# Both expert tables in one gather per slot, with the gate applied in groups of four and the sums made by diagonal matmuls

### What is the reference?

```python
PEER_KEYS, PEER_HEADS, PEER_TOPK, PEER_BLOCK = 128, 8, 16, 128   # D_MODEL 1024, SEQ 512, DEPTH 2
...
def peer_ffn(h, wq, subkeys, u_tab, v_tab):
    """PEER: 8 retrieval heads, product keys (2 x 128 sub-keys), top-16 single-neuron experts per head."""
    B, S, D = h.shape
    T = B * S
    hf = h.reshape(T, D)
    q = (hf @ wq).reshape(T, PEER_HEADS, 2, PEER_DKEY // 2)
    scores = jnp.einsum('thjd,hjkd->thjk', q, subkeys).astype(jnp.float32)
    top_s, top_i = lax.top_k(scores, PEER_TOPK)
    cand = top_s[:, :, 0, :, None] + top_s[:, :, 1, None, :]
    best_s, best_c = lax.top_k(cand.reshape(T, PEER_HEADS, PEER_TOPK * PEER_TOPK), PEER_TOPK)
    i1 = jnp.take_along_axis(top_i[:, :, 0], best_c // PEER_TOPK, axis=-1)
    i2 = jnp.take_along_axis(top_i[:, :, 1], best_c % PEER_TOPK, axis=-1)
    nblk = T // PEER_BLOCK
    experts = (i1 * PEER_KEYS + i2).reshape(nblk, PEER_BLOCK, PEER_HEADS * PEER_TOPK)
    gates = jax.nn.softmax(best_s, axis=-1).reshape(nblk, PEER_BLOCK, PEER_HEADS * PEER_TOPK)
    xb = hf.reshape(nblk, PEER_BLOCK, D)

    def block(args):
        xt, et, gt = args
        act = jax.nn.gelu(jnp.einsum('td,tkd->tk', xt, u_tab[et]).astype(jnp.float32))
        return jnp.einsum('tk,tkd->td', gt * act, v_tab[et].astype(jnp.float32))

    out = lax.map(block, (xb, experts, gates))
    return out.reshape(B, S, D)
```

### What was edited?

The two tables are joined before the launch into one, `peer_uv`, with rows of 8 KB (`u` then `v`). One gather per slot brings both halves into one of ten buffers (eight in a tile of their own, two in parts of `MOD`). VectorE takes the dots from the first half. After four slots a short chain computes the four gates (Square and Exp on ScalarE, the rest on VectorE), ScalarE makes four 128x128 diagonals, and PE multiplies each with the buffer's second half, two matmuls of 512 columns, adding up in PSUM. A buffer is free after its matmuls. The next tile's router is cut into single operations, which VectorE puts between the dots, two at a time. The loops of the stage are unrolled within a layer.

```diff
-RING = 16
+RING = 10
+GROUP = 4
+DIAGS = 8
...
+        def route(dve, t, scratch):
+
+            EQ, CA, B2, B2f, EX = scratch
+            done = 0 if t == 1 else route_ops[t - 1]
+            n = done
+
+            def step(ins):
+                nonlocal n
+                n += 1
+                ins.then_inc(route_step, 1)
+
+            def top16(values):
+                for half in range(2):
+                    at = slice(8 * half, 8 * half + 8)
+                    step(dve.max(pick_top[:, at], values))
+                    yield "op"
+                    dve.wait_ge(route_step, n)
+                    step(dve.max_index(pick_at[:, at], pick_top[:, at], values))
+                    yield "op"
+                    if half == 0:
+                        dve.wait_ge(route_step, n)
+                        step(dve.match_replace(values, pick_top[:, at], values, LOWEST))
+                        yield "op"
+                        dve.wait_ge(route_step, n)
+
+            for j in range(2 * PH):
+                if n > done:
+                    dve.wait_ge(route_step, n)
+                step(dve.tensor_copy(pick[:, :], SC[:, t, j, :]))
+                yield "op"
+                dve.wait_ge(route_step, n)
+                yield from top16(pick[:, :])
+                dve.wait_ge(route_step, n)
+                step(dve.tensor_copy(T1[:, j, :], pick_top[:, :]))
+                yield "op"
+                step(dve.tensor_copy(I1f[:, j, :], pick_at[:, :]))
+                yield "op"
+            for h in range(PH):
+                dve.wait_ge(route_step, n)
+                step(dve.tensor_tensor(CA.rearrange("p (x y) -> p x y", x=TOPK),
+                                       T1[:, 2 * h, :].unsqueeze(2).to_broadcast([P, TOPK, TOPK]),
+                                       T1[:, 2 * h + 1, :].unsqueeze(1).to_broadcast([P, TOPK, TOPK]), ALU.add))
+                yield "op"
+                dve.wait_ge(route_step, n)
+                yield from top16(CA)
+                dve.wait_ge(route_step, n)
+                step(dve.tensor_copy(B1[:, h, :], pick_top[:, :]))
+                yield "op"
+                step(dve.tensor_copy(BC[:, h, :], pick_at[:, :]))
+                yield "op"
+            gate = GATE[:, t, :].rearrange("p (h s) -> p h s", h=PH)
+            bc = BC[:, :, :].rearrange("p h s -> p (h s)")
+            dve.wait_ge(route_step, n)
+            dve.tensor_tensor(gate, B1[:, :, :], B1[:, :, 0:1].to_broadcast([P, PH, TOPK]),
+                              ALU.subtract).then_inc(g_in, 1)
+            yield "gates"
+            step(dve.tensor_scalar(B2[:, 0, :], bc, 4, None, ALU.logical_shift_right))
+            yield "op"
+            step(dve.tensor_scalar(B2[:, 1, :], bc, 15, None, ALU.bitwise_and))
+            yield "op"
+            dve.wait_ge(route_step, n)
+            step(dve.tensor_copy(B2f[:, :, :], B2[:, :, :]))
+            yield "op"
+            i4 = I1f[:, :, :].rearrange("p (h j) k -> p h j k", j=2)
+            eq4 = EQ.rearrange("p (h s) k -> p h s k", h=PH)
+            for i in range(2):
+                dve.wait_ge(route_step, n)
+                step(dve.tensor_tensor(EQ, B2f[:, i, :].unsqueeze(2).to_broadcast([P, SLOTS, TOPK]),
+                                       lst[:, :].unsqueeze(1).to_broadcast([P, SLOTS, TOPK]), ALU.is_equal))
+                yield "wide"
+                dve.wait_ge(route_step, n)
+                step(dve.tensor_tensor(eq4, eq4, i4[:, :, i, :].unsqueeze(2).to_broadcast([P, PH, TOPK, TOPK]),
+                                       ALU.mult))
+                yield "wide"
+                dve.wait_ge(route_step, n)
+                step(dve.tensor_reduce(EX[:, i, :], EQ, AX.X, ALU.add))
+                yield "wide"
+            dve.wait_ge(route_step, n)
+            step(dve.scalar_tensor_tensor(EX[:, 0, :], EX[:, 0, :], float(KEYS), EX[:, 1, :], ALU.mult, ALU.add))
+            yield "op"
+            dve.wait_ge(route_step, n)
+            dve.tensor_scalar(IDX[:, t, :], EX[:, 0, :], loff[:, 0:1], None, ALU.add).then_inc(idx_done, 1)
+            yield "experts"
+            dve.wait_ge(g_exp, t + 1)
+            step(dve.tensor_reduce(SU[:, :], gate, AX.X, ALU.add))
+            yield "op"
+            dve.wait_ge(route_step, n)
+            step(dve.reciprocal(SU[:, :], SU[:, :]))
+            yield "op"
+            dve.wait_ge(route_step, n)
+            step(dve.tensor_tensor(gate, gate, SU[:, :].unsqueeze(2).to_broadcast([P, PH, TOPK]), ALU.mult))
+            route_ops[t] = n
+            yield "op"
+
...
-        rows = sb("rows_ring", [P, RING, D])
...
+        rows = sb("rows_ring", [P, RING - 2, 2 * D])
+        ring = [rows[:, b, :] for b in range(RING - 2)] + \
+            [MOD[:, 2 * b:2 * b + 2, :].rearrange("p s d -> p (s d)") for b in range(2)]
+        DIAG = sb("DIAG", [P, DIAGS, P])
+        Y = sb("Y", [P, 2, SLOTS])
+        SQ, Z, E, G_, W = (sb(f"v_{s}", [P, 2, GROUP]) for s in ("sq", "z", "e", "g", "w"))
+        tab = a["peer_uv"].rearrange("l e d -> (l e) d")
+        GROUPS_ = SLOTS // GROUP
 
         with nc.Block() as block:
+            @block.gpsimd
+            def _(pool):
+                for n in range(T * SLOTS):
+                    t, s = divmod(n, SLOTS)
+                    if s == 0:
+                        pool.wait_ge(idx_done, t + 1)
+                    if n >= RING:
+                        pool.wait_ge(summed, n - RING + 1)
+                    pool.indirect_dma_start(
+                        out=ring[n % RING], out_offset=None, in_=tab,
+                        in_offset=bass.IndirectOffsetOnAxis(ap=IDX[:, t, s:s + 1], axis=0)).then_inc(ring_in[n % RING], 16)
+
             @block.scalar
             def _(act):
-                def stage_u(t, g, half):
...
+                for g in range(T * GROUPS_):
+                    t, gt = divmod(g, GROUPS_)
+                    act.wait_ge(dotted, GROUP * (g + 1))
+                    act.activation(SQ[:, g % 2, :], Y[:, t % 2, gt * GROUP:(gt + 1) * GROUP], ACT.Square)\
+                        .then_inc(squared, 1)
+                    act.wait_ge(shaped, g + 1)
+                    act.activation(E[:, g % 2, :], Z[:, g % 2, :], ACT.Exp).then_inc(exped, 1)
+                    act.wait_ge(weighed, g + 1)
+                    for q in range(GROUP):
+                        n = g * GROUP + q
+                        if n >= DIAGS:
+                            act.wait_ge(summed, n - DIAGS + 1)
+                        act.activation(DIAG[:, n % DIAGS, :], eye[:, :], ACT.Copy, scale=W[:, g % 2, q:q + 1])\
+                            .then_inc(diag_in, 1)
+                    if gt == GROUPS_ - 4 and t + 1 < T:
+                        act.wait_ge(g_in, t + 2)
+                        act.activation(GATE[:, t + 1, :], GATE[:, t + 1, :], ACT.Exp).then_inc(g_exp, 1)
 
             @block.tensor
             def _(pe):
-                for t in range(T):
+                for n in range(T * SLOTS):
+                    t, s = divmod(n, SLOTS)
                     bank = 2 * (t % 2)
-                    pe.wait_ge(idx_done, t + 1)
...
+                    if s == 0 and t >= 2:
+                        pe.wait_ge(out_step, t - 1)
+                    pe.wait_ge(diag_in, n + 1)
+                    for c in range(2):
+                        mm = pe.matmul(PS[:, bank + c, :], DIAG[:, n % DIAGS, :],
+                                       ring[n % RING][:, D + c * 512:D + (c + 1) * 512],
+                                       start=(s == 0), stop=(s == SLOTS - 1), skip_group_check=True)
+                    mm.then_inc(summed, 1)
 
             @block.vector
             def _(dve):
-                link.eng = dve
...
+                work, made, seen = None, 0, ""
+
+                def pull(k):
+                    nonlocal work, made, seen
+                    for _ in range(k):
+                        if work is not None:
+                            seen = next(work, None)
+                            if seen is None:
+                                work = None
+                            made += 1
+
+                steps = 0
+
+                def finish(t):
+                    sums = PS[:, 2 * (t % 2):2 * (t % 2) + 2, :].rearrange("p b c -> p (b c)")
+                    dve.wait_ge(summed, SLOTS * (t + 1))
+                    link(dve.tensor_tensor(sums, sums, MOD[:, 5, :], ALU.mult))
+                    link(dve.tensor_tensor(X[:, t, :], X[:, t, :], sums, ALU.add), out_step)
+
+                for g in range(T * GROUPS_):
+                    t, gt = divmod(g, GROUPS_)
+                    p = g % 2
+                    if gt == 0 and t + 1 < T:
+                        work = route(dve, t + 1, later)
+                    for q in range(GROUP):
+                        n = g * GROUP + q
+                        s = n % SLOTS
+                        uses = (T * SLOTS - n % RING + RING - 1) // RING
```

(96 more changed lines are left out.)

### What does the profiler show before the change?

One profiled execution on the slowest core, in us unless ns is written; L12 is line 12 of the kernel. 1 busy time (PEld: TensorE's weight loads), 2 busy tenths in 40 slices (PEclk: granted clock), 3 DMA queues, 4 the chain that ended last, 5 costly groups with the idle time before them and its releaser, 6 DMA issues. The chain is left out here.

```text
span 4563.4 us, 34280 instructions
## 1 busy us (share of the span) xinstructions
PE 1967.8 (43%) x8946; PEld 986.6 (22%) x8946; DVE 2549.3 (56%) x5624; ACT 358.7 (8%) x906; POOL 2255.7 (49%) x2116
## 2 busy tenths in 40 slices
PE   4875777503402502402457939683042043034034
PEld 2454545300000100100123727362010000000000
DVE  2086533788487388384012854337973874874830
ACT  0022221100000000000001123210000000000000
POOL 0040000277777777777601200003777777777775
PEclk7977598856756656856878865887576576567567
DMA  4141014399999999999932400144999999999998
GB/s 146 64 121 49 1 47 139 113 365 409 389 361 385 402 354 410 405 356 409 369 139 62 129 12 1 46 157 167 403 409 366 360 399 371 360 390 390 368 409 335
DMA packets 391322, 1205.71 MB, mean 264 GB/s; under 512 B 51453, under 2 KB 98429, under 8 KB 390950
## 3 DMA queue, kind: packets, MB, share of 16 engines
q0 software_dynamic: 294912, 1073.87, 61.0%
q1 hardware_dynamic: 96294, 130.28, 8.5%
HBM read 1201.90 MB, written 2.12 MB: 264 GB/s over the span
## 5 line engine op out<-in xcount | busy, mean ns | idle before, releaser
L1024 POOL DMA_INDIRECT rows_ring<-in_peer_u,idx_next x1024 | 1157.0, 1130 | 1425.3 <-ACT idx_next L965 1113.9
L1067 DVE SCALAR_TENSOR_TENSOR rows_ring<-rows_ring,H 128x1024 f32<-128x1024 f32 x1024 | 1247.1, 1225 | 181.2 <-DMA rows_ring<-in_peer_u,idx_next 147.8
L1024 POOL DMA_INDIRECT rows_ring<-in_peer_v,idx_next x1024 | 994.9, 972 | 311.9 <-issue 293.9
L1049 PE MATMUL PS<-rows_ring,MOD 128*32 128x512 f32 x4096 | 721.8, 839 | 593.3 <-DMA rows_ring<-in_peer_v,idx_next 586.3
L1036 PE MATMUL PS<-eye,W 128*128 128x128 f32 x8 | 3.8, 475 | 1484.9 <-DVE W L1079 1484.9
L1049 PEld LDWEIGHTS PS<-rows_ring,MOD 128*32 128x32 f32 x4096 | 156.1, 133 | 1149.7 <-issue 1149.7
L1089 DVE TENSOR_TENSOR ACC<-PS,MOD 128x1024 f32<-128x1024 f32 x8 | 9.8, 1225 | 693.0 <-PE PS L1049 693.0
L1036 PEld LDWEIGHTS PS<-eye,W 128*128 128x128 f32 x8 | 1.5, 182 | 1486.9 <-DVE W L1079 1486.9
L232 POOL TENSOR_SCALAR F<-steps,K 128x512 f32<-128x512 f32 x16 | 29.2, 1823 | 469.2 <-DVE K L363 467.7
L889 PE MATMUL PS<-HT,WQ 128*128 128x128 f32 (+1 forms) x1024 | 228.2, 387 | 10.5 <-DMA WQ<-in_peer_wq 10.5
L1375 PE MATMUL PS<-WI,HT 128*128 128x456 f32 x512 | 199.8, 554 | 17.4 <-DMA WI<-in_w_in 17.4
(11 more groups left out here) (290 smaller groups left out, 2731.8 us busy)
## 6 DMA issues: line engine op xcount, KB each, us to landing
MW<-in_w_ada SPq DMA_DIRECT2D x32, 1024.0 KB, 5.2
WQ<-in_peer_wq SPq DMA_DIRECT2D x16, 2048.0 KB, 8.2
WA<-in_w_ada SPq DMA_DIRECT2D x8, 2048.0 KB, 11.9
rows_ring<-in_peer_u,idx_next POOLq DMA_INDIRECT x1024, 6.4
rows_ring<-in_peer_v,idx_next POOLq DMA_INDIRECT x1024, 8.5
WI<-in_w_in SPq DMA_DIRECT2D x8, 1824.0 KB, 7.2
WO<-in_w_out SPq DMA_DIRECT2D x2, 4096.0 KB, 15.3
MOD<-in_b_ada SPq DMA_DIRECT2D x2, 3072.0 KB, 10.4
```

Of the source, the lines that this page charges most:

```text
L1024: pool.indirect_dma_start(out=rows[:, b, :], out_offset=None, in_=tabs[side], in_offset=bass.IndirectOffsetOnAxis(ap=nxt[:, half, b:b + 1] ...
L1049: mm = pe.matmul(PS[32 * j:32 * j + 32, bank + c, :], WX[:, 32 * j + k, :], rows[:, b, c * 512:(c + 1) * 512], start=(k == 0), stop=(k == 31),
L1067: dve.scalar_tensor_tensor(rows[:, b, :], rows[:, b, :], 1.0, H[:, t, :], ALU.mult, ALU.mult, accum_out=W[:, 0, bass.ds(g * RING + b, 1)])\
```

### How fast was the old version?

| | before |
|---|---|
| median of 3 runs | 4576.2 us (4562.71 to 4586.03) |
| profiled execution, time / span | 4565.18 us / 4563.4 us |
| DVE busy | 2549.3 us (56%) |
| POOL busy | 2255.7 us (49%) |
| PE busy | 1967.8 us (43%) |
| ACT busy | 358.7 us (8%) |
| gather queue (q0) | 294912 packets, 1073.87 MB, 61.0% of 16 engines' span |
| landing after issue, median | `u` rows 6.4 us, `v` rows 8.5 us |

### What was predicted before the run?

It took DMA bandwidth (409 GB/s) or VectorE as the limit, near 1,335 us per layer. About 55 us less per layer, 110 to 120 us in all, gave 4,460 us, range 4,330 to 4,590.

### Did it help?

The kernel now needs 3.8% less time.

The kernel after takes 4378.5 us (median of 10 runs, 4372.9 to 4391.6) against 4563.3 us before (median of 10, 4515.9 to 4589.6): a ratio of 0.9622, 95% interval 0.9591 to 0.9653. The medians are 185 us apart; the ratio of runs corresponds to 172 us. The forecast was 4,460 us.

A forecast was written before the change was run, and what follows sets the result against it.

The forecast's parts named there:

- the two durations: Expert stage: GpSimd busy 1,130 ns per gather beside the dots, 972 ns beside the sums, plus about 0.3 us of issue.
- The step on the slow half: Expert stage before: gathers beside dots are the slow half; the change halves the number of gathers, with 1.05 MB each.
- the saving per layer: Expert stage: near 1,335 us per layer with start and end, against about 1,387 us; about 55 us less.
- VectorE's group of four slots: New expert stage: dots, router steps and gate chain sum to 10.3 us, level with DMA's 10.25 us at 409 GB/s.
- All three terms: VectorE's work per group of four slots: four dots 5.2 us, router steps 3.4 us, gate chain 1.7 us.
- the list that was read for it: Router list of eight operations, 3.27 us, from which eight router steps per group were estimated at 3.4 us.
- PE fit: Expert stage: PE's two full matmuls per slot fit, 593 ns each, perhaps 0.86 us at the low clock.
- The stalls foreseen: Expert stage: wide operations and the short ring of ten cost some stalls; 335 us per tile with router, 320 without.
- The strongest way to the other side: Gate chain's trips cost 3.5 us per group, held slots starve the ring: kernel 4,690 us; slower given 0.16.

### Why was the prediction right, and short of the size?

**The main cause.** The gain is, in the main, that GpSimd no longer sets the pace of the gathers, which had cost the old kernel 148 us. Before, each 0.52 MB needed a gather of its own. Those issued beside the dots averaged 1.13 us and 0.30 us of issue, 1.43 us or 367 GB/s, because a gather that starts early under a dot with both inputs in SBUF is held until the dot's end (it ended 0.81 us after the dot, and took 1.63 us in place of 0.95). With nothing changed in the old kernel but that the dots read H from PSUM, the flow was 409 GB/s throughout and the time fell from 4,558 to 4,410 us. The prediction had read the two durations rightly (1,130 ns beside dots, 972 ns beside sums) but gave no reason for them. In the new kernel each gather brings 1.05 MB, one slot takes 2.49 us, and GpSimd waits for buffers; the PSUM operand then changed nothing (4,377 against 4,379 us). With the one gather per slot split into two of 4 KB in the new kernel, the hold was back and the kernel took 4,735 us; with H read from PSUM as well it took 4,459, 276 us less.

The rule for this is in the Trainium skill, SBUF — State Buffer, section Who interferes with whom: a VectorE instruction with two SBUF inputs contends with a GpSimd instruction that reads SBUF, and with at most one SBUF input outside the two-port modes it does not. These runs agree: 1,130 ns a gather beside the former, 940 ns beside the latter. That the held part is GpSimd's read of its indices is inferred; the runs show only the hold.

**A second cause, which the prediction did not have.** It took 409 GB/s as what the DMA engines can do. That is their ceiling with rows of 4 KB. Three kernels stayed at 409 to 410 GB/s with the DMA share at 1.03, outside their dips: the old one with H read from PSUM, and the new one with two gathers of 4 KB per slot, from the two tables and from the joined one. There GpSimd issued fast enough for 422 GB/s. With one gather of 8 KB it was 421. With dots from PSUM in both, two gathers per slot took 4,459 us and one took 4,377: 81 us. Reading the two 4 KB pieces from adjacent places did not help (4,469 us). Whether the packet's size or the number of gathers makes the difference is not shown; both change together.

The Trainium skill, DMA: Bandwidth & Descriptors, section Where 436 GB/s comes from, puts the fabric's ceiling at 435 GB/s and the HBM side at about 358 GB/s for one core, and says that for transfers between HBM and SBUF the HBM side binds, though it also names a measured 425 GB/s. Here one core alone read 421 GB/s from HBM, so 358 is not a limit in this use. Its section Why small descriptors are slow names a fixed cost of about 3 cycles a packet, at 32 bytes a cycle. An estimate from that is 131 cycles for 4 KB and 259 for 8 KB, 1.2% less per byte; measured was 2.9% (421 against 409), so this cost alone does not explain it.

**The step on the slow half** (the half with dots is the slow one, by the gathers' own durations) was right, and half as many gathers was the right thing to count.

**The step that was mis-sized is the saving per layer, 55 us; measured were 83 and 88.** First, the old stage was taken at 1,387 us, bytes over flow, while the new one was put at 1,335 with start and end; from first gather to last operation the old one took 1,403 and 1,407 us, so 16 to 20 us per layer were lost in the comparison alone. The other 15 us are the new stage, 1,320 us in place of 1,335. There two terms were off together: the flow was 421, not 409 GB/s, and VectorE's group of four slots, summed to 10.3 us, would have held the flow at 409 even so. These are the lines of a group in the kernel after, from gate chain to gate chain (the router's operations left out):

```profile
1313.44 0.16 DVE L1136 TENSOR_TENSOR v_g<-Y,GATE 128x4 f32<-128x4 f32 x1
...
1314.47 0.17 DVE L1147 TENSOR_SCALAR v_e<-v_e 128x4 f32<-128x4 f32 x1 [0.24 <-ACT v_e L1073]
...
1314.99 1.23 DVE L1130 SCALAR_TENSOR_TENSOR rows_ring<-rows_ring,H 128x1024 f32<-128x1024 f32 x1
...
1317.13 1.23 DVE L1130 SCALAR_TENSOR_TENSOR rows_ring<-rows_ring,H 128x1024 f32<-128x1024 f32 x1 [0.43 <-DMA rows_ring<-in_peer_uv,IDX]
...
1319.62 1.23 DVE L1130 SCALAR_TENSOR_TENSOR rows_ring<-rows_ring,H 128x1024 f32<-128x1024 f32 x1 [0.59 <-DMA rows_ring<-in_peer_uv,IDX]
...
1322.11 1.23 DVE L1130 SCALAR_TENSOR_TENSOR rows_ring<-rows_ring,H 128x1024 f32<-128x1024 f32 x1 [0.65 <-DMA rows_ring<-in_peer_uv,IDX]
...
1323.37 0.16 DVE L1136 TENSOR_TENSOR v_g<-Y,GATE 128x4 f32<-128x4 f32 x1
```

The group takes 9.93 us, which is 422 GB/s, and 1.67 us of it is VectorE waiting for rows; 8.3 us was its work. All three terms had been put too dear. The dots took about 4.7 us, not 5.2: three times the next operation began 1.15 us after the dot's start. The chain took 1.55 us up to the next dot, some 0.3 us of router work included, not 1.7 without it. The router took about 2.3 us in all, not 3.4: the list that was read for it had 0.52 us of loop wait in its 3.27 us.

**PE fit, but with far less room than the prediction gave it.** It put two matmuls per slot at 593 ns each, perhaps 0.86 us at the low clock. The page of the kernel after has 4,096 records for 1,024 slots, four per slot: each of these float32 matmuls shows as two. The records follow each other every 0.86 us while the granted clock was 0.51 (1315.5 to 1319.0 us) and every 0.43 us while it was 1.00 (1319.0 to 1323.5 us), as the weight loads show:

```profile
1316.55 0.34 PEld L1094 LDWEIGHTS PS<-MOD,DIAG 128*128 128x128 f32 x1 [0.52 <-issue]
1317.41 0.34 PEld L1094 LDWEIGHTS PS<-MOD,DIAG 128*128 128x128 f32 x1 [0.52 <-issue]
...
1319.46 0.19 PEld L1094 LDWEIGHTS PS<-MOD,DIAG 128*128 128x128 f32 x1 [0.24 <-issue]
1319.89 0.19 PEld L1094 LDWEIGHTS PS<-MOD,DIAG 128*128 128x128 f32 x1 [0.24 <-issue]
```

That is 3.44 or 1.72 us of PE per slot, where a slot has 2.49 us. PE kept up because the granted clock was 0.91 on average over 1000 to 2000 us; at the low level throughout it would have been the slowest engine. The prediction did not work this out, so here it had luck.

**The stalls foreseen came.** In the two groups where the router's six wide operations of 2.29 us stand, the flow falls to 320 and 230 GB/s for 10 us each. Over 1000 to 2000 us, which holds a layer's three such places, the flow averages 411 instead of 421, which is 24 us per layer, 48 us in all. With the wide operations pulled one at a time and outside the gate chain the ratio was 0.9621 against 0.9622, so that place was not shown to be cheaper.

**The strongest way to the other side**, a gate chain of 3.5 us that starves the ring, did not occur: ScalarE's two trips were mostly covered (Square took 0.20 us, and VectorE waited 0.24 us for Exp).

**The sum.** Kernels that ran side by side divide the gain. The old kernel went from 4,558 to 4,410 us with H in PSUM: 148 us less, the hold of the gathers. From there to the new kernel with two gathers of 4 KB per slot, H in PSUM too, it is 4,459 us: 49 us more. The dips that come with the router between the dots have this size: 399 GB/s in place of 409 over 1000 to 2000 us, 24 us per layer. So putting the two halves into one stream gained nothing by itself; it cost, and it is what the joined gather needs. One gather of 8 KB in place of the two brings 4,377 us: 81 us less. Together that is 180 us. With H in SBUF the new kernel takes 4,379 us, the same, since GpSimd has time to spare.

### What carries over to other kernels?

Where an indirect gather is issued back to back, compare bytes over (gather duration + issue) with the flow before blaming DMA bandwidth, and look whether long gathers begin under a VectorE instruction with two SBUF inputs; one operand in PSUM removed the hold here without touching the structure, for 148 of the 180 us. Fetch more per index if both tables are read with the same index: here it halved the issues and the packets, and raised the flow from 409 to 421 GB/s. When old and new stages are compared, take both from the first gather to the last operation, and price interleaved operations without the loop overhead that their old home had.

### What did the runs show of the hardware that was not expected?

- A gather that started early under a dot with two SBUF inputs ended 0.81 us after that dot; alone it took 0.94 us, whether it moved 4 KB or 8 KB to a partition.
- The DMA share reads 1.03 at 409 GB/s and 1.01 at 421: a share near 1 did not mean that the flow was at its highest, and in the `u` halves it read 0.95 to 0.99 at 345 to 373 GB/s, where GpSimd was the limit.
- A float32 matmul of 128x512 shows as two records, 0.43 us apart at the granted clock of 1.00 and 0.86 us at 0.51.
- Gathers with rows of 4 KB: 409 to 410 GB/s; of 8 KB: 421 to 422 GB/s, one core. Where the 4 KB lay, in two tables or side by side, made no difference.
